# RMS norms by token halves: the last chunks of a projection and the first iteration of the next stage in two halves of 256 tokens

**Profiler page.** The page is one execution under the profiler, slowest core; times in us unless marked ns, Lnnn a source line. Parts: engine busy times, 40 slices in busy tenths (PEclk is TensorE's granted clock), DMA queues, the critical chain, the costliest instruction groups (busy, mean ns, idle before and its releaser), DMA issues.

```text
span 2589.7 us, 31356 instructions
## 1 busy us (share of the span) xinstructions
PE 2473.0 (95%) x12551; PEld 2014.8 (78%) x12551; DVE 1236.6 (48%) x1573; ACT 811.3 (31%) x851; POOL 308.8 (12%) x217
## 2 busy tenths in 40 slices
PE   7799999999999989999989899999999999999999
PEld 6687788887896668888858657888887977788887
DVE  8835433345335573333553555544334535544532
ACT  5422422224125532222242463222222322322222
POOL 6503000013000040000322013000031001200000
PEclk9899999999999999999999999999999989999999
DMA  2432233233320012332332102333333210233232
GB/s 53 97 104 81 82 98 98 77 90 94 98 98 1 17 65 98 98 98 78 90 97 98 50 16 82 98 98 93 87 98 93 88 65 30 85 98 98 83 90 89
DMA packets 254434, 210.24 MB, mean 81 GB/s; under 512 B 7156, under 2 KB 252298, under 8 KB 254250
## 3 DMA queue, kind: packets, MB, share of 16 engines
q1 hardware_dynamic: 250682, 205.99, 25.8%
q0 software_dynamic: 976, 1.74, 0.3%
q10 hardware_dynamic: 2656, 0.72, 0.1%
HBM read 203.97 MB, written 2.10 MB: 80 GB/s over the span
## 4 chain that ended last, share of the span: by engine, by line
PE 89%; DVE 5%; ACT 2%; issue 1%; POOL 1%; SPq 1%; DMA 0%; DVEq 0%; POOLq 0%; ACTq 0%
PE psum L807 15%; PE psum L809 15%; PE psum L808 15%; PE psum L843 9%; PE psum L844 9%; PE psum L845 9%; PE psum L947 2%; PE psum L949 2%; PE psum L948 2%; SPq L407 1%; POOL tmp_a L537 1%; PE psum L979 1%; PE psum L997 1%; PE psum L973 1%; PE psum L1197 1%
## 5 line engine op out<-in xcount | busy, mean ns | idle before, releaser
L1379 ACT CAST w_hi<-w_stage 128x2048 fp32r<-128x2048 f32 x209 | 399.7, 1912 | 1366.8 <-PE psum L809 742.8
L1975 DVE TENSOR_TENSOR w_lo<-w_stage,w_hi 128x2048 fp32r<-128x2048 f32 x202 | 477.1, 2362 | 671.1 <-ACT w_hi L1379 671.1
L843 PE MATMUL psum<-x_hi,w_hi 128*128 128x512 f32 x944 | 375.7, 398 | 33.2 <-DVE x_lo L2110 16.1
L844 PE MATMUL psum<-x_lo,w_hi 128*128 128x512 f32 x944 | 372.6, 395 | 0.0
L845 PE MATMUL psum<-x_hi,w_lo 128*128 128x512 f32 x944 | 372.0, 394 | 0.0
L807 PE MATMUL psum<-x_hi,w_hi 128*128 128x512 f32 x944 | 367.2, 389 | 0.0
L808 PE MATMUL psum<-x_lo,w_hi 128*128 128x512 f32 x944 | 367.2, 389 | 0.0
L809 PE MATMUL psum<-x_hi,w_lo 128*128 128x512 f32 x944 | 367.2, 389 | 0.0
L807 PE MATMUL psum<-hidden_hi,w_hi 128*128 128x512 f32 x768 | 300.6, 391 | 6.6 <-DVE w_lo L1975 3.1
L809 PE MATMUL psum<-hidden_hi,w_lo 128*128 128x512 f32 x768 | 298.9, 389 | 0.0
L808 PE MATMUL psum<-hidden_lo,w_hi 128*128 128x512 f32 x768 | 298.9, 389 | 0.0
(11 more groups left out here) (399 smaller groups left out, 3011.5 us busy)
## 6 DMA issues: line engine op xcount, KB each, us to landing
w_stage<-in_ffn_w_gu_dram SPq DMA_DIRECT2D x44, 1024.0 KB, 5.1
w_stage<-in_ffn_w_down_dram SPq DMA_DIRECT2D x64, 704.0 KB, 4.5
w_stage<-in_ffn_w_gate_dram SPq DMA_DIRECT2D x22, 1024.0 KB, 5.4
w_stage<-in_ffn_w_up_dram SPq DMA_DIRECT2D x22, 1024.0 KB, 5.3
w_stage<-in_sb_w_qkv_dram SPq DMA_DIRECT2D x12, 1024.0 KB, 5.1
w_stage<-in_od_w_in_dram SPq DMA_DIRECT2D x12, 1024.0 KB, 5.3
w_stage<-in_ev_w_in_dram SPq DMA_DIRECT2D x10, 1024.0 KB, 5.1
w_stage<-in_ssm_w_glu_dram SPq DMA_DIRECT2D x8, 1024.0 KB, 5.4
```

The lines of the kernel that those rows point to most:

```text
L843: nc.tensor.matmul(dst[u], hi, x_hi, start=(k == order[0]), stop=False)
L844: nc.tensor.matmul(dst[u], hi, x_lo, start=False, stop=False)
L1379: nc.scalar.copy(whi[:, half, :], wst[:, half, :]).then_inc(whi_done, 1)
L1975: V.tensor_tensor(wlo[:, half, :], wst[:, half, :], whi[:, half, :].bitcast(F32), ALU.subtract).then_inc(wlo_done, 1)
```

**Starting point.**

- time, median of 3: 2585.69 us (2585.51 to 2586.07)
- the profiled execution, its own time: 2591.37 us
- its span in the profile: 2589.7 us
- TensorE matmuls busy: 2473.0 us, 95% of the span
- TensorE weight loads busy: 2014.8 us, 78%
- VectorE / ScalarE / GpSimd busy: 1236.6 / 811.3 / 308.8 us
- mean granted TensorE clock: 0.981 of full speed
- TensorE's idle time before its first product after norms 4 to 7, ended by VectorE's low part: 14.8 us in 4 waits, the longest 3.8 us
- 256-column matmuls: 384 on each of lines 947, 948 and 949, 285 to 286 ns each

**Computes.**

```python
def rms_norm(x, g):
    return x * lax.rsqrt(jnp.mean(x * x, -1, keepdims=True) + EPS) * g

def second_block(x, ...):
    for layer in range(2):
        h = rms_norm(x, norm_mix_g[layer])
        mix = even_mixer(h, ...) if layer % 2 == 0 else gla_mixer(h, ...)   # both end in "@ w_out"
        x = x + mix
        h = rms_norm(x, norm_ffn_g[layer])
        x = x + conv_ffn(h, ...)      # (silu(causal_dwconv(h @ w_gate)) * (h @ w_up)) @ w_down, hidden size 2816
    return x
```

**Modification.** For the norms 5, 6 and 7 the last chunks of the projection (units 2 and 3 of the last iteration of `ev_out` and `od_out`, the last unit of `cdown0`) run first for tokens 0 to 255 and then for tokens 256 to 511. The mean square, the reciprocal root, the scaling and the split into high and low parts are made half by half too, 16 half chunks in all. The next stage's first iteration runs all four units for the first half and then all four for the second; its units signal their end in the second half. The cast of tile 1 stands after ScalarE's ninth half chunk, and VectorE's memset that hands tile 1 on stands behind all 16 half chunks. At norm 6 the last unit uses both tiles until its end, and the split of the next stage's tile 0 moves in between the half chunks. Three half matmuls with ones take the place of two full ones at norms 5 and 7, for each half (two at norm 6); GpSimd sums six chunks there (seven at norm 6). Counts of semaphores change to fit and are left out here.

```diff
+HALF = SEQ // 2
+TOKEN_HALVES = (slice(0, HALF), slice(HALF, SEQ))
+HALVED_LAST = {"ev_out": 2, "cdown0": 1, "od_out": 2}
...
+            def half_products(dst, name, tile, col, ks, xh, xl, k0, h, start, stop):
+                wh, wl = tile_view(whi, name, tile), tile_view(wlo, name, tile)
+                tokens = TOKEN_HALVES[h]
+                for k in ks:
+                    hi, lo = wh[:, k, col:col + P], wl[:, k, col:col + P]
+                    x_hi, x_lo = xh[:, k0 + k, tokens], xl[:, k0 + k, tokens]
+                    nc.tensor.matmul(dst[:, tokens], hi, x_hi, start=(start and k == ks[0]), stop=False)
+                    nc.tensor.matmul(dst[:, tokens], hi, x_lo, start=False, stop=False)
+                    mm = nc.tensor.matmul(dst[:, tokens], lo, x_hi, start=False, stop=(stop and k == ks[-1]))
+                return mm
+            def half_mean_square(n, h):
+                tokens, last = TOKEN_HALVES[h], halved_chunks(n)
+                if h == 0:
+                    pe.wait_ge(acc_link, acc_count(n - 1) + 2 * last[0] - 1)
+                else:
+                    pe.wait_ge(act_link, link_count(n) + 2)
+                nc.tensor.matmul(bank[5][:, tokens], ones_mean[:, :], acc[:, tokens], start=True, stop=False)
+                for c in last:
+                    pe.wait_ge(ln_sq, sq_count(n) + h * len(last) + (c - last[0]) + 1)
+                    mm = nc.tensor.matmul(bank[5][:, tokens], ones_mean[:, :], sq[:, c % 2, tokens], start=False,
+                                          stop=(c == last[-1]))
+                mm.then_inc(ln_sq_used, 1)
+            def halved_units(name, xh, xl, n):
+                st = ST[name]
+                pe.wait_ge(wlo_done, (st.it0 + st.iters - 1) * 2 + 2)
+                for h in range(2):
+                    for u in range(2):
+                        if h == 0:
+                            pe.wait_ge(evac_done, chunk_done(n, 2 + u))
+                        else:
+                            pe.wait_ge(evac_done, half_done(n, 0, 6 + u))
+                        early = 5 if h == 1 and u == 0 else 0
+                        if early:
+                            half_products(bank[2 + u], name, 1, u * P, range(0, early), xh, xl, 0, h, True, False)
+                            half_mean_square(n, 0)
+                        half_products(bank[2 + u], name, 1, u * P, range(early, DC), xh, xl, 0, h, not early,
+                                      True).then_inc(part_done, 1)
+            def halved_unit(name, n):
+                st = ST[name]
+                pe.wait_ge(evac_done, chunk_done(n, DC - 3))
+                for h in range(2):
+                    for tile in range(2):
+                        if h == 0:
+                            pe.wait_ge(hid_ready, st.pair0 - (1 - tile) * DOWN_K)
+                            pe.wait_ge(wlo_done, (st.it0 + DC - 1) * 2 + tile + 1)
+                        early = 4 if h == 1 and tile == 0 else 0
+                        if early:
+                            half_products(bank[1 + h], name, tile, 0, range(0, early), hhi, hlo, 0, h, True, False)
+                            half_mean_square(n, 0)
+                        mm = half_products(bank[1 + h], name, tile, 0, range(early, DOWN_K), hhi, hlo, tile * DOWN_K, h,
+                                           tile == 0 and not early, tile == 1)
+                        if h == 1 or tile == 1:
+                            mm.then_inc(part_done, 1)
+            def first_units_by_halves(name, xh, xl, n):
+                st = ST[name]
+                for h in range(2):
+                    tokens = TOKEN_HALVES[h]
+                    for pair in range(2):
+                        wh, wl = tile_view(whi, name, pair), tile_view(wlo, name, pair)
+                        if h == 0:
+                            pe.wait_ge(wlo_done, st.it0 * 2 + 1 + pair)
+                            if pair == 1:
+                                pe.wait_ge(evac_done, st.evac0)
+                        for k in range(DC):
+                            pe.wait_ge(x_ready, x_count(n) + h * DC + k + 1)
+                            for u in range(2):
+                                dst = bank[2 * pair + u][:, tokens]
+                                hi, lo = wh[:, k, u * P:(u + 1) * P], wl[:, k, u * P:(u + 1) * P]
+                                nc.tensor.matmul(dst, hi, xh[:, k, tokens], start=(k == 0), stop=False)
+                                nc.tensor.matmul(dst, hi, xl[:, k, tokens], start=False, stop=False)
+                                mm = nc.tensor.matmul(dst, lo, xh[:, k, tokens], start=False, stop=(k == DC - 1))
+                                if h == 1 and k == DC - 1:
+                                    mm.then_inc(part_done, 1)
+                            if pair == 0 and h == 0 and k == 1:
+                                half_mean_square(n, 1)
...
+                    if norm_in is not None and i == 0:
+                        first_units_by_halves(name, xh, xl, norm_in)
+                        return
...
+                    if norm_out is not None and i == st.iters - 1:
+                        halved_units(name, xh, xl, norm_out)
+                        return
...
+                        if norm_out is not None and i * 2 + u == DC - 1:
+                            halved_unit(name, norm_out)
+                            return
...
             def rms_norm(n):
-                if n > 4:
-                    m = sq_count(n)
-                    act.wait_ge(evac_done, chunk_done(n, DC - 1))
-                    act.wait_ge(ln_sq_used, m)
-                    nc.scalar.activation(sq[:, 0, :], res[:, DC - 1, :], ACT.Square).then_inc(ln_sq, 1)
-                act.wait_ge(ln_sq_used, sq_count(n + 1))
-                nc.scalar.activation(rstd, bank[7 if n == 4 else 5], ACT.Ln, bias=eps_rms[:, 0:1]).then_inc(act_link, 1)
-                act.wait_ge(act_link, 2 * n + 1)
+                act.wait_ge(ln_sq_used, DC)
+                nc.scalar.activation(rstd, bank[7], ACT.Ln, bias=eps_rms[:, 0:1]).then_inc(act_link, 1)
+                act.wait_ge(act_link, link_count(n) + 1)
                 nc.scalar.activation(rstd_all, rstd, ACT.Exp, scale=-0.5).then_inc(act_link, 1)
                 for c in range(DC):
-                    act.wait_ge(rms_t, (n - 4) * DC + c + 1)
+                    act.wait_ge(rms_t, c + 1)
                     nc.scalar.copy(xhi[:, c, :], scaled[c % 2]).then_inc(ln_hi, 1)
-                    if n > 4 and c == 2:
-                        st = ST[norm_stage[n]]
+            def rms_by_halves(n):
+                st, last = ST[norm_stage[n]], halved_chunks(n)
+                done = DC + 2 * DC * (n - 5)
+                def square(c, h):
+                    tokens = TOKEN_HALVES[h]
+                    act.wait_ge(evac_done, half_done(n, h, c))
+                    nc.scalar.activation(sq[:, c % 2, tokens], res[:, c, tokens], ACT.Square).then_inc(ln_sq, 1)
+                def rstd_of(h):
+                    tokens = TOKEN_HALVES[h]
+                    act.wait_ge(ln_sq_used, sq_used(n) + h + 1)
+                    nc.scalar.activation(tmp_b[:, 0, tokens], bank[5][:, tokens], ACT.Ln, bias=eps_rms[:, 0:1]).then_inc(act_link, 1)
+                    act.wait_ge(act_link, link_count(n) + 2 * h + 1)
+                    nc.scalar.activation(rstd_half[h], tmp_b[:, 0, tokens], ACT.Exp, scale=-0.5).then_inc(act_link, 1)
+                def high(m):
+                    act.wait_ge(rms_t, done + m + 1)
+                    nc.scalar.copy(xhi[:, m % DC, TOKEN_HALVES[m // DC]], scaled[m % 2][:, 0:HALF]).then_inc(ln_hi, 1)
+                act.wait_ge(ln_sq_used, sq_used(n))
+                for c in last:
+                    square(c, 0)
+                rstd_of(0)
+                for m in range(2 * DC):
+                    high(m)
+                    if m == 1 and n == 6:
+                        split(st.it0 + st.iters, 0, st.part1 - 1)
+                    if m == 2 and n != 6:
+                        square(DC - 2, 1)
+                    if m == 3:
+                        square(DC - 1, 1)
+                    if m == 5:
+                        rstd_of(1)
+                    if m == DC:
                         split(st.it0 + st.iters, 1, st.part1)
...
             def rms(n, gcol):
-                dve.wait_ge(act_link, 2 * n + 2)
-                first = (n - 4) * DC
+                dve.wait_ge(act_link, link_count(n) + 2)
                 for c in range(DC + 1):
                     if 2 <= c < DC:
-                        dve.wait_ge(x_ready, n * DC + c - 1)
+                        dve.wait_ge(x_ready, x_count(n) + c - 1)
                     if c < DC:
                         V.scalar_tensor_tensor(scaled[c % 2], res[:, c, :], prm[:, gcol + c:gcol + c + 1], rstd_all,
                                                ALU.mult, ALU.mult).then_inc(rms_t, 1)
-                        if n > 4 and c == DC - 1:
```

(122 more changed lines are left out.)

**Forecast.** The prediction took TensorE (95% busy) to bound the kernel. Counting from 2585.7 us, it added 12 to 18 us at the norms plus 2 to 4 for banks: 2601 us, between 2590 and 2611; slower 0.85.

**After the run.** Run time went up by 0.56%.

The changed kernel takes 2605.47 us (median of 6 runs, 2603.51 to 2608.84) against 2590.33 us for the kernel before, measured beside it (6 runs, 2585.51 to 2595.47). The medians differ by 15.1 us; the ratio is 1.0056, 95% interval 1.0037 to 1.0075, which is 14.5 us slower, with an interval from 9.6 to 19.4. The time is inside the predicted range and on the predicted side. Three of the six runs of the kernel before lie near 2585.7 us, from which the prediction counted, and three near 2595. The profiled execution took 2607.69 us, its span is 2606.0 us, 16.3 us above the span before.

The account below looks back on a forecast made before the run.

Parts of the forecast that it names:

- The gap of about 6.4 us at each norm goes: At norms 5 to 7, TensorE's idle gap after the last product: nearly all of 6.4 us a norm is removed.
- A new wait near 7 us at each norm: Next stage's first iteration: units 2 and 3 need tile 1 after about 10 us, handed on at 17 to 18.
- Some slow-clock matmuls behind it: TensorE, right after the wait for tile 1: some matmuls run at the slow clock; no separate size given.
- Narrow products cost about 6 us: 450 full products split into 256 columns: about 0.013 us more for each, 6 us in all.
- More sums with ones cost about 1 us at each norm: Sums with ones on TensorE at norms 5 to 7: about 1 us a norm added for more of them.
- Banks of units 0 and 1 come free 1 to 2 us late in each conv stage: In the two conv stages: banks of units 0 and 1 come free late, 1 to 2 us each, 2 to 4 together.
- Counted from the end of half 0 of the projection, the iteration ends at 40 to 41.5 us: Next stage's first iteration: its end moves from 35.7 us to 40 to 41.5, so 4 to 6 us later each norm.
- The sum, 12 to 18 us plus 2 to 4: Whole kernel: 12 to 18 us from later iteration ends at three norms, plus 2 to 4 from conv-stage banks.
- The strongest way to the other side, half chunks near 0.7 us: VectorE's half chunks nearer 0.7 us and hand-over before a long wait: about 2577 us; chance of faster 0.09.

**Why the prediction was right, and which of its terms were off.**

The main cause of the 14.5 us: **the second weight tile of the next stage comes too late for the new order of the work.** The change runs all four units of the next stage's first iteration for one half of the tokens first, so TensorE needs tile 1 after 5.8 us of products instead of 10.9. But the tile is cast on ScalarE only after the ninth of sixteen half chunks, and handed on by a VectorE memset only after the sixteenth. TensorE stood 5.8 us for that hand-over at each of the three norms, 17.4 us in all, and ran at half clock for a few microseconds afterwards. With tile 1 cast and handed on earlier, and nothing else altered, the waits fell to 0.6 us and the kernel measured 0.9988 of the kernel before (0.9973 to 1.0003) instead of 1.0056. With the first iteration's order put back, and the cast and the memset left where they were, it measured 0.9982 (0.9966 to 0.9999).

Point by point, with what the prediction said:

- *The gap of about 6.4 us at each norm goes.* Right. In the changed kernel TensorE is busy without a break from the projection's second half through the next stage's first products at norms 5 and 7, and has two breaks of 0.7 us at norm 6. The change does what it was built for. With the wait taken away, what is left of the gain shows as 3 us or so (the interval reaches from 7 us faster to 1 us slower), and as 4.7 us with the order put back (0.3 to 8.8).
- *A new wait near 7 us at each norm.* Right in mechanism, 1 us too long. After norm 5 TensorE was through half 0 of units 0 and 1 at 9.9 us from the first scaling of a half chunk, as predicted (10), but the hand-over came at 15.7 us and not at 17 to 18. A half chunk took VectorE 0.85 us, not 0.9, and the cast of 1.9 us held VectorE up for only 0.9. The terms that the prediction names, sixteen half chunks of 0.9 us and the cast, add up to 16.3; the rest of its 17 to 18 was not named.
- *Some slow-clock matmuls behind it.* Right. Behind the three waits the matmuls ran at half clock for 3.1, 3.8 and 5.3 us, 0.213 us apart where 0.12 is the full pace: 5.6 us lost.
- *Narrow products cost about 6 us.* Not contradicted, but not confirmed by a time. In the run with the early tile 144 narrow matmuls took 17.3 us, 0.120 each, where full ones take 0.227. That makes 0.013 us more for each of 450 full products, 6 us. Put alone into the old kernel they moved the profiled stages by 5.7 us, but the measured time by only 1.0 us (-2.6 to +4.9).
- *More sums with ones cost about 1 us at each norm.* Less than half of what they cost. Three sums in a row took TensorE 1.3 us, twice at norms 5 and 7, and two in a row 0.9 us, twice at norm 6: 2.6, 1.7 and 2.6 us, 6.9 in all. In the kernel before they had stood inside the gap, where TensorE had nothing else to do.
- *Banks of units 0 and 1 come free 1 to 2 us late in each conv stage.* Right: two breaks of about 1.1 and 0.8 us in each, 3.8 in all, gone with the order put back.
- *Counted from the end of half 0 of the projection, the iteration ends at 40 to 41.5 us, 4 to 6 us later than before at each norm.* Too late at norm 5: it ended at 38.8. Without the banks the three iterations lost 2.8, 4.1 and 5.0 us, 12 us in all and at the lower end of the 12 to 18.
- *The sum, 12 to 18 us plus 2 to 4.* The ledger from the starts of the matmuls in the two traces: waits 17.8 (three breaks of 5.94 us beyond the pace), slow clock 5.6, banks 3.8, narrow products 6, sums with ones 6.9, two short waits for a weight tile at norm 6 1.4, together 41.5. Against it stand the gaps of 19.2 us, and 6.5 us that units 0 and 1 had lost before to the half clock behind the gaps. That leaves 15.8, as much as the jumps at the norms. The 6.5 us and the 1.4 us were terms in no sentence of the prediction. So the close agreement of its 2601 us with the measured difference (15.3 us above the time that it counted from, against 15.1) is in part luck: the wait was set too long and a credit was left out, and the sums with ones were set too low.
- *The strongest way to the other side, half chunks near 0.7 us.* It did not come; they took 0.85. An estimate from the traces says that it would not have been enough. With half chunks of 0.7 us the cast would have started about 7 us from the first scaling instead of 8.3, and GpSimd, 2 us later with 4.5 us of work, would have ended at 13.5, where TensorE needed the tile at 9.9.

The Trainium skill, page "TensorE: Matmul & The Clock Gate", Part 1, says that the array is throttled by default and that activity releases it, and that the number of cold matmuls varies from run to run. The traces agree: 0.51 of the clock (1.2 GHz) behind the wait after norm 5, 1.00 (2.4 GHz) before it and again 3.1 us later. The half clock lasted 3.1 us after norm 5 and 5.3 after norm 7 in the changed kernel, and 4.0 and 2.9 in the run with only the cast early, behind waits of nearly the same length.

The same page of the Trainium skill, section "Back-to-back issue gap", gives N/2.4 + 2.5 ns for the isolated gap between matmuls, which would make the narrow products cost 450 times 2.5 ns, an estimate of 1.1 us. The traces show 120 ns for 256 columns and 227 for 512, a fixed part of 13 ns and about 6 us; the measurement decides.

**What to carry to other kernels.**

When a loop is reordered so that an operand is needed earlier, move its producers and the signal that hands it on as well, and compare two times: when the consumer first needs it in the new order, and when the last engine in its chain signals it. A signal issued by a busy engine at the end of its list can hold a finished tile back: 5.0 us here, when only the cast was moved. Splitting work in halves also adds sums and small fixed costs. Here sums with ones and narrow products took 12.9 us of TensorE's time, against 19.2 us of gaps that the split hid, so price them side by side.

**What was not expected of the hardware.**

A float32 matmul with ones over 256 columns appears as two instructions 0.22 us apart, 0.43 us in all, where a rounded product of the same width takes 0.12. Each set of two or three of them cost 0.9 or 1.3 us in TensorE's path, 6.9 us over the kernel.

The same wait of 5.94 us was followed by 3.1 us at half clock after norm 5 and by 5.3 us after norm 7. That is 0.9 of the 2.1 us by which norm 7 lost more than norm 5. The rest is that the kernel before had lost 1.2 us more to the half clock after norm 5 than after norm 7. So the price of one and the same wait differed by 0.9 us within one execution.
